# The seven block products of a weight chunk in another order, and the ring of staged rows in the order in which the rows end

## What was changed

In the new order the lower right weight block (block 3) is multiplied fourth in place of sixth, the upper right one (block 1) sixth in place of second, and each staged row gets its quarters in another order: the row of the second half is complete with the fifth product, that of the first half with the seventh. The two rows of a chunk change places in the ring. The loads of a chunk's weight blocks go in the order 2, 3, 0 and later 1 in place of 2, 0, 1 and later 3, and the waits follow. The number of products, copies, additions, loads and stores is as before.

```diff
-H_FORM = (0, 2, 5, 1, 4, 6, 3)
-W_BLOCK = (0, 1, 0, 2, 4, 3, 4)
-QUARTER = ((0, 0), (0, 0), (1, 0), (1, 1), (1, 1), (1, 0), (0, 1))
-COPIED, ADDED = {0: 1, 2: 2, 3: 3, 6: 4}, {1: 1, 4: 2, 5: 3}
-NEEDS_COPY = {1: 1, 4: 3, 5: 2}
+H_FORM = (0, 1, 5, 6, 4, 2, 3)
+W_BLOCK = (0, 2, 0, 3, 4, 1, 4)
+QUARTER = ((0, 0), (1, 1), (1, 0), (1, 0), (1, 1), (0, 0), (0, 1))
+COPIED, ADDED = {0: 1, 1: 2, 2: 3, 6: 4}, {3: 1, 4: 2, 5: 3}
+NEEDS_COPY = {3: 3, 4: 2, 5: 1}
...
-            row = stage[:, (2 * (c - CH_B) + half) % RING]
+            row = stage[:, (2 * (c - CH_B) + 1 - half) % RING]
...
                     sp.wait_ge(s_wl, c)
                 sp.dma_start(chunk_cols(wraw, c), wt[c - 1] if c else w_first).then_inc(s_wraw, 16)
-            def weight_blocks(x, blocks=(2, 0, 1, 3)):
+            def weight_blocks(x, blocks=(2, 3, 0, 1)):
                 for i in blocks:
-                    if x and i == 2:
-                        sp.wait_ge(s_wl, CH_U + N_FORM * (x - 1) + 4)
-                    elif x and i == 3:
-                        sp.wait_ge(s_wl, CH_U + N_FORM * (x - 1) + 6)
+                    if x and i:
+                        sp.wait_ge(s_wl, CH_U + N_FORM * (x - 1) + {2: 2, 3: 4, 1: 6}[i])
                     elif x:
                         sp.wait_ge(s_wsum, 4 * x + 4)
-                    sp.dma_start(w_blk[:, i], w_blocks[x, i]).then_inc(s_blk[i // 2], 16)
+                    sp.dma_start(w_blk[:, i], w_blocks[x, i]).then_inc(s_blk[0 if i == 1 else 1], 16)
             def stored(i):
...
                 if i % 2 == 0:
                     sp.wait_ge(s_ev, groups_done(c))
                 if c < CH_Z:
-                    sp.wait_ge(s_ed, added(c - CH_U, 5 if i % 2 else 1))
+                    sp.wait_ge(s_ed, added(c - CH_U, 4 if i % 2 else 5))
                 else:
-                    sp.wait_ge(s_ef, activations(c) + ADDED[5 if i % 2 else 1])
-                sp.dma_start(pt[i * P:(i + 1) * P, :], stage[:, i % RING]).then_inc(s_st[i % RING], 16)
+                    sp.wait_ge(s_ef, activations(c) + ADDED[4 if i % 2 else 5])
+                sp.dma_start(pt[i * P:(i + 1) * P, :], stage[:, (i ^ 1) % RING]).then_inc(s_st[(i ^ 1) % RING], 16)
             tile_cols = bc_d.rearrange("(n p) t -> p n t", p=P)
...
-                    weight_blocks(c - CH_U + 1, (2, 0, 1))
+                    weight_blocks(c - CH_U + 1, (2, 3, 0))
                 if 0 < k <= NT // 2:
                     early_stored(2 * k - 1)
                 if 0 < k < NT // 2:
                     early_loads(2 * k + 1)
                 if CH_U <= c < N_CHUNK - 1:
-                    weight_blocks(c - CH_U + 1, (3,))
+                    weight_blocks(c - CH_U + 1, (1,))
                 if k == 0:
                     early_loads(1)
                 if 0 <= k < NT // 2:
...
                 if p >= 3:
                     act.wait_ge(s_grp, PLAIN_GROUPS + p - 2)
-                if i in (2, 3, 4, 6):
-                    act.wait_ge(s_wsum, 4 * x + {4: 5, 3: 6, 2: 7, 6: 8}[i])
+                if i in (1, 2, 4, 6):
+                    act.wait_ge(s_wsum, 4 * x + {4: 5, 1: 6, 2: 7, 6: 8}[i])
+                elif i == 5:
+                    act.wait_ge(s_blk[0], 16 * (x + 1))
                 else:
-                    act.wait_ge(s_blk[W_BLOCK[i] // 2], 32 * (x + 1))
+                    act.wait_ge(s_blk[1], 48 * (x + 1))
...
-                if i in (0, 2) and c >= CH_B:
-                    old = 2 * (c - CH_B) + i // 2 - RING
+                if i in (0, 1) and c >= CH_B:
+                    old = 2 * (c - CH_B) + 1 - i - RING
                     if 0 <= old < KEPT_BLOCKS:
-                        act.wait_ge(s_bconv, (old ^ 1) + 1)
+                        act.wait_ge(s_bconv, old + 1)
                     elif old >= 0:
...
-                if i in (2, 5, 6):
-                    quarter_activated(x, {2: 1, 5: 4, 6: 5}[i])
+                if i in (4, 5, 6):
+                    quarter_activated(x, i - 1)
...
             def conv_first(n):
                 row, x = n ^ 1, CH_B - CH_U + n // 2
-                act.wait_ge(s_ed, added(x, 1 if n % 2 else 5))
+                act.wait_ge(s_ed, added(x, 5 if n % 2 else 4))
...
                 a11, a12, a21, a22, s = (w_blk[:, i] for i in range(5))
                 if n == 0:
-                    dve.wait_ge(s_blk[1], 32 * (x + 1))
+                    dve.wait_ge(s_blk[1], 48 * (x + 1))
                     if x:
                         dve.wait_ge(s_wl, CH_U + N_FORM * x)
                     ins = nv.tensor_tensor(s, a21, a22, ALU.add)
                 elif n == 1:
-                    dve.wait_ge(s_blk[0], 32 * (x + 1))
                     dve.wait_ge(s_wsum, 4 * x + 5)
                     ins = nv.tensor_tensor(a21, a11, a21, ALU.subtract)
                 elif n == 2:
...
                     pe.wait_ge(s_ed, added(x - 1, 5))
                 elif i == 1:
                     pe.wait_ge(s_ev, copied(x - 1, 6))
-                elif i in (3, 6):
+                elif i in (5, 6):
                     pe.wait_ge(s_ed, added(x, i - 2))
                 else:
                     pe.wait_ge(s_ev, copied(x, i - 2))
-                if x == 0 and i in (2, 3, 4, 5):
-                    pe.wait_ge(s_hl, 2 * NT + (2, 4, 1, 3)[i - 2])
+                if x == 0 and i in (1, 2, 3, 4):
+                    pe.wait_ge(s_hl, 2 * NT + (4, 2, 3, 1)[i - 1])
                 (wh, wl), (hh, hl) = wf[p % 3], hf[H_FORM[i]]
                 for k in range(KD // 2):
-                    ins = mm3(ps[(x + i) % 2], wh[:, k], wl[:, k], hh[:, k], hl[:, k], k == 0 and i in (0, 1, 3), k == KD // 2 - 1,
-                              goes_on=i in (2, 4, 5, 6))
+                    ins = mm3(ps[(x + i) % 2], wh[:, k], wl[:, k], hh[:, k], hl[:, k], k == 0 and i in (0, 1, 5), k == KD // 2 - 1,
+                              goes_on=i in (2, 3, 4, 6))
                 ins.then_inc(s_grp, 1)
 
             def bias_products():
```

More of the change, by code:

```diff
@@ L1345, in conv_first @@
                     act.wait_ge(s_bsq, min(n - 1, NQ))
-                nc.scalar.activation(co[:, n % 2], stage[:, row % RING], ACT.Copy, scale=b_cw[:, row, 3:4]).then_inc(s_bsilu, 1)
+                nc.scalar.activation(co[:, n % 2], stage[:, n % RING], ACT.Copy, scale=b_cw[:, row, 3:4]).then_inc(s_bsilu, 1)
             def conv_silu(n):
@@ L1785, in weight_sum @@
                 else:
-                    dve.wait_ge(s_blk[0], 32 * (x + 1))
+                    dve.wait_ge(s_blk[0], 16 * (x + 1))
                     dve.wait_ge(s_wl, CH_U + N_FORM * x + 5)
@@ L1877, in conv @@
                 dve.wait_ge(s_bsilu, conv_started(n))
-                raw, o = stage[:, row % RING], co[:, n % 2]
+                raw, o = stage[:, n % RING], co[:, n % 2]
                 for d in range(1, 4):
```

## The computation

```python
h = rmsnorm(x, norm_mix_g[l])
proj = jnp.einsum('btd,dn->btn', h, w_in[l])
(a_u, a_v, b_q, b_k, b_v, b_z, b_beta, b_alpha, c_q, c_k, c_v, gates) = jnp.split(proj, splits, axis=-1)
y_a = spatial_gating_mixer(a_u, a_v, a_w_s[l], a_b_s[l], a_ln_g[l], a_ln_b[l])
y_b = gated_deltanet_mixer(b_q, b_k, b_v, b_z, b_beta, b_alpha, b_conv_w[l], ...)
y_c = dilated_attention_mixer(c_q, c_k, c_v, rel_bias)
gates = jax.nn.sigmoid(gates.reshape(B, T, N_BRANCH, D))
merged = gates[:, :, 0] * (y_a @ w_branch[l, 0]) + gates[:, :, 1] * (y_b @ w_branch[l, 1]) + gates[:, :, 2] * (y_c @ w_branch[l, 2])
x = x + merged @ w_out[l]
x = x + hierarchical_moe(rmsnorm(x, norm_ffn_g[l]), ...)
```

## Where the time went without the edit

| what | before |
|---|---|
| median of three runs | 1901.19 us |
| profiled execution | 1902.41 us, span 1900.3 us, mean granted TensorE clock 0.985 |
| TensorE (PE) busy | 1826.3 us (96%) |
| VectorE (DVE) busy | 1340.1 us (71%) |
| ScalarE (ACT) busy | 1060.9 us (56%) |
| the products (lines 747 to 749 with hf and wf) | 120.9 to 917.0 us, 238 products |

### Profiler output for the unedited kernel

One profiled execution on the slowest core, in us unless ns is written; L12 is line 12 of the kernel. 1 busy time (PEld: TensorE's weight loads), 2 busy tenths in 40 slices (PEclk: granted clock), 3 DMA queues, 4 the chain that ended last, 5 costly groups with the idle time before them and its releaser, 6 DMA issues.

```text
span 1900.3 us, 27080 instructions
## 1 busy us (share of the span) xinstructions
PE 1826.3 (96%) x9326; PEld 1533.6 (81%) x9326; DVE 1340.1 (71%) x1787; ACT 1060.9 (56%) x1564; POOL 330.7 (17%) x493
## 2 busy tenths in 40 slices
PE   6999999999999999999999999989999999999984
PEld 6998887777888888888887788868888888888872
DVE  5468887676775656565565672469889888988965
ACT  5255555333445777775463122137877877877852
POOL 1000001003132324221001000012233223223210
PEclk9999999999999999999999999989999999999997
DMA  6323335998666555537757843268999999999956
GB/s 238 112 72 100 117 118 189 325 341 296 198 203 186 187 171 191 182 128 229 248 213 276 316 162 126 83 259 320 371 388 389 392 394 391 386 388 387 374 189 270
DMA packets 185130, 470.76 MB, mean 248 GB/s; under 512 B 29567, under 2 KB 59215, under 8 KB 183500
## 3 DMA queue, kind: packets, MB, share of 16 engines
q1 hardware_dynamic: 145708, 373.60, 53.6%
q0 software_dynamic: 28960, 77.04, 12.1%
q10 hardware_dynamic: 10368, 18.88, 2.8%
HBM read 380.61 MB, written 105.61 MB: 256 GB/s over the span
## 4 chain that ended last, share of the span: by engine, by line
PE 46%; DVE 3%; DMA 2%; ACT 1%; issue 1%; SPq 0%; POOL 0%; DVEq 0%; POOLq 0%; ACTq 0%
PE psum L747 12%; PE psum L749 12%; PE psum L748 12%; PE psum L3035 1%; DVE e_l L2418 1%; PE psum L2959 1%; PE psum L3057 1%; PE psum L3095 1%; PE psum L3096 1%; DMA y_raw<-y_scratch 1%; DMA br_l<-branch_low_scratch 1%; PE psum L2841 0%; PE psum L2815 0%; PE psum L2849 0%; PE psum L2715 0%
## 5 line engine op out<-in xcount | busy, mean ns | idle before, releaser
L2418 DVE TENSOR_TENSOR e_l<-e_raw,e_h 128x2048 fp32r<-128x2048 f32 x190 | 424.3, 2287 | 32.9 <-ACT e_h L1636 32.2
L747 PE MATMUL psum<-hf_h,wf_l 128*128 128x512 f32 x952 | 381.9, 401 | 14.7 <-DVE stage L1797 9.4
L1636 ACT CAST e_h<-e_raw 128x2048 fp32r<-128x2048 f32 x190 | 355.7, 1927 | 41.0 <-DMA e_raw<-in_w_e 35.1
L749 PE MATMUL psum<-hf_h,wf_h 128*128 128x512 f32 x952 | 372.7, 392 | 0.0
L748 PE MATMUL psum<-hf_l,wf_h 128*128 128x512 f32 x952 | 372.1, 391 | 0.0
L1767 DVE TENSOR_TENSOR wf_l<-w_blk,wf_h 128x512 fp32r<-128x512 f32 x238 | 163.6, 689 | 197.2 <-ACT wf_h L1282 196.7
L1282 ACT CAST wf_h<-w_blk 128x512 fp32r<-128x512 f32 x238 | 147.2, 622 | 153.7 <-PE psum L749 133.4
L747 PEld LDWEIGHTS psum<-hf_h,wf_l 128*128 128x128 f32 x952 | 179.8, 189 | 52.4 <-issue 18.4
L749 PEld LDWEIGHTS psum<-hf_h,wf_h 128*128 128x128 f32 x952 | 179.4, 188 | 38.8
L748 PEld LDWEIGHTS psum<-hf_l,wf_h 128*128 128x128 f32 x952 | 180.0, 189 | 34.4
L747 PE MATMUL psum<-e_h,xT_l 128*128 128x512 f32 x512 | 202.9, 396 | 1.4 <-DVE xT_l L2424 1.4
(11 more groups left out here) (420 smaller groups left out, 3361.7 us busy)
## 6 DMA issues: line engine op xcount, KB each, us to landing
e_raw<-in_w_e SPq DMA_DIRECT2D x192, 1024.0 KB, 9.7
w_blk<-in_w_blocks SPq DMA_DIRECT2D x136, 256.0 KB, 3.0
pt_scratch<-stage SPq DMA_DIRECT2D x52, 512.0 KB, 3.6
gate<-pt_scratch SPq DMA_DIRECT2D x24, 512.0 KB, 6.4
e_rows<-rows_scratch SPq DMA_DIRECT2D x8, 1280.0 KB, 9.4
h_scratch<-xn SPq DMA_DIRECT2D x16, 512.0 KB, 3.6
yg<-expert_rows SPq DMA_DIRECT2D x16, 512.0 KB, 9.7
c_all<-attention_scratch POOLq DMA_DIRECT2D x4, 1560.0 KB, 7.7
```

The lines of the kernel that those rows point to most:

```text
L747: nc.tensor.matmul(out_ap, ll, rh, start=first, stop=False, skip_group_check=goes_on)
L749: return nc.tensor.matmul(out_ap, lh, rh, start=False, stop=last, skip_group_check=goes_on)
L1636: nc.scalar.copy(e_h[:, c], e_raw[:, c]).then_inc(s_eh13 if c < 4 else s_eh2, 1)
L2418: nv.tensor_tensor(e_l[:, c], e_raw[:, c], e_h[:, c].bitcast(F32), ALU.subtract).then_inc(s_el13 if c < 4 else s_el2, 1)
```

## Measured

Change in run time: -0.73%.

The changed kernel took 1888.14 us (median of six runs, 1887.01 to 1889.27) against 1901.58 us (six runs, 1900.9 to 1903.46) of the kernel before: ratio 0.9927, 95% interval 0.9914 to 0.9940, so 13.4 us less. The profiled execution took 1889.03 us with a span of 1887.3 us and a mean granted clock of 0.986.

The account below looks back on a forecast made before the run. TensorE was taken to bound the kernel, so only its idle time, about 17 us with clock dips, could be won. 1901.2 - 6.6 - 6.5 + 1.5 = 1889.6 us, range 1884 to 1897.

Parts of the forecast that it names:

- The bound: In the products only TensorE's idle stretches can be won: 14.7 us of waits plus 2.7 us of clock dips.
- The cause: Lower right block, free two products earlier and no longer loaded last on SyncE, spares VectorE's 10.5 us of waits.
- The first term: ScalarE's copies claiming ring rows: TensorE's 5.3 us of waits and the first clock dip won, 6.6 us.
- The second term: TensorE's waits for VectorE's additions: about 60% of 9.4 us and of the second clock dip won, 6.5 us.
- The term given back: In the products, about 1.5 us lost again because three additions now stand together.
- The way to slower: Twelve gate chunks: next chunk's first copy meets a late row store; 26 us back, near 1916 us; slower 0.04.

Follow-up runs that it names:

- only the place late: Changed kernel with the lower right block's load behind the early DeltaNet loads, still let go after the fourth product's split: 1899.22 us, ratio 0.9981 to the kernel before.
- only the release late: Changed kernel with the lower right block's load ahead of the early loads but held until the sixth product's split: 1895.73 us, ratio 0.9967 to the kernel before.

## Afterwards

### Why the prediction came out right, and which of its terms did not

The change took 13.4 us (1901.58 to 1888.14 us, ratio 0.9927); 1889.6 us was forecast. The main cause is the lower right weight block, which arrives in time in chunks 15 to 19. In these chunks 13.7 us were saved, and with that block's load put back behind the early DeltaNet loads and behind the split of the sixth product the kernel took 1902.61 us against 1901.84 us before, so nothing of the gain was left. The early block is not enough by itself: moved ahead in the kernel before, it changed nothing (ratio 0.9999).

- **The bound.** The prediction said that only TensorE's idle time in the products could be won, 14.7 us of waits and 2.7 us of clock dips. The total stayed inside this bound: the products took 782.5 us in place of 797.0 us, TensorE's waits for staged rows fell from 14.7 to 4.5 us, and both dips (0.79 and 0.96 granted) went to 1.00 with the idle time. But about 3 us of the 14.5 us came from outside the two terms, 2.0 us of them out of TensorE's busy time (below). The dips were put too low, at 1.3 and 1.4 us, because their share was multiplied with busy time. In the kernel before each is 3.4 us at half the clock, 1.7 us. Length, busy us of TensorE, its weight loads, VectorE, ScalarE and GpSimd, granted clock, DMA share and GB/s:

```profile
312.27:315.68 3.41, 3.41 (x10) 2.62 (x9) 1.92 (x2) 3.39 (x4) 0.94 (x2) 0.50 0.24 77
465.87:469.28 3.41, 3.37 (x8) 2.73 (x9) 2.39 (x4) 0.62 (x1) 3.41 (x6) 0.50 0.68 161
```

- **The cause.** The prediction said that VectorE's 10.5 us of waits for the block, and its additions behind them, would go because the block is free earlier and goes out ahead of the early loads. Shown: the wait went from 10.5 us to none, and came back as 14.3 us with the block late, together with TensorE's wait for additions (9.4 us before, 1.5 us after, 9.6 us with the block late). Place and release count both: with only the place late the kernel was 0.19% under the time before, with only the release late 0.33%, with the full change 0.73%. The Trainium skill, "DMA: Bandwidth & Descriptors", section "Queues, rings and completion order", says that SyncE owns one ring on each of the 16 DMA engines and that each engine consumes descriptors in ring order. The traces agree: the blocks issued in chunks 15 to 17 of the kernel before, behind 1.8 MB of early loads, landed 7.6 to 8.7 us after their issue, and 2.7 to 2.9 us with that load alone moved ahead of them. The longest wait, in chunk 18, had no early load ahead of the block but a store of 512 KB and GpSimd's loads beside it; which of the two made it late is not separated.
- **The first term, mis-sized.** The prediction put 6.6 us on the copy that no longer waits for convolutions and row stores, 5.3 us of TensorE's waits and 1.3 us of a dip. The mechanism held (33.6 us of waits for convolutions went to none). But only 3.4 us of the 5.3 us lay in chunks 11 and 12, with the dip; 0.8 us lay in chunk 7, of which 0.6 us stayed, and 1.1 us, for a store, in chunk 15. Chunks 11 and 12 gave 4.1 us, and 1.0 us of it came back in the next chunk: there ScalarE's table loads (1.28 us each) stand ahead of a copy, and TensorE, now early, waits for it where before it came late anyway. ScalarE after the change:

```profile
317.65 1.28 ACT L1366 ACT_TABLE_LOAD   x1
...
319.34 1.28 ACT L1369 ACT_TABLE_LOAD   x1
...
320.80 0.57 ACT L1300 COPY stage<-psum 128x512 f32<-128x512 f32 x1
```

- **The second term, mis-sized.** It took 60% of the 9.4 us and of the second dip, 6.5 us, for the block, since the early loads would still crowd the queue. They did not keep the block late, and chunks 15 to 19 gave 13.7 us: TensorE's idle time there fell from 11.5 to 1.5 us and its busy time from 115.6 to 111.9 us. Of the idle time 8.3 us were waits for additions, and 0.5 us of these was left; 1.1 us was the wait behind a store that the first term had counted. The busy time lost the dip's 1.7 us; why another 2.0 us went stays open. With the block late 10.9 us of the 13.7 came back; the other 2.8 us stayed with the new ring and products.
- **The term given back, too small and put on the wrong cause.** The prediction gave back 1.5 us because three additions now stand together. TensorE's waits for additions are only 1.5 us in all; 3.6 us were given back elsewhere, 1.6 us in chunks 13 and 14 and 2.0 us in chunks 35 to 37. In chunk 37 the first copy ran at 884.8 us though its product had ended near 882 us; of its waits only that for a row's store, issued at 877.9 us, is left to explain this (inferred: the profile puts the wait down to TensorE). With the block's load late again, the profile does name that store there, with 4.0 us of ScalarE's wait and 2.3 us of TensorE's.
- **The way to slower.** The prediction named the claim on a row whose store is late in the gate chunks (26 to 37), at 26 us. It costs the changed kernel no more than the 2.0 us of chunks 35 to 37, but it is real: with the new ring on the old products, which complete the row later, the kernel took 1919.9 us, 0.91% more than before, and ScalarE waited 46.6 us for stores in place of 17.4 us, TensorE 13.8 us for copies in place of 5.3 us. The order of the products is what keeps this away.

The total came out near the forecast because one term was 2.5 us too high, another 7 us too low, and the part given back 2 us too low, counted by chunks (about 1 us more was lost ahead of the products, in the scatter of their start). That these errors cancelled is luck; where the time would come from was argued rightly. The gains also are not separable: with the block's load moved first in the kernel before, the wait that it removed came back as a wait for the ring (TensorE's waits for additions 4.6 us in place of 9.4 us, for copies 10.2 us in place of 5.3 us, in one execution 5.1 us above the median).

### What to carry to other kernels

A load's lateness is read from its issue on the queue, not from its size: find what stands ahead of it in the issuing engine's program, and give the last place to the operand that is wanted last. Where two orders depend on each other, as the order of products, loads and ring slots do here, each alone can be neutral or harmful: count for every slot the products between the end of its last use and its next claim before one is moved. Time won at a wait is partly paid at the next one on the same engine, so subtract the waits that the late arrival had hidden.

### What the runs showed of the hardware that was not expected

Issuing a DMA is not always short: on SyncE of the changed kernel the weight blocks' median was 0.33 us, but that of the early DeltaNet loads of 1280 KB (e_rows) was 3.11 us and one of the row stores took 3.81 us, and all that stands behind it in the program waits that long. In the stretch of the early loads, 340 to 480 us, block loads landed later than elsewhere (their median over the whole kernel is 3.0 us before and 3.3 us after), and even later after the change. From issue to landing, in that stretch of the kernel before and of the changed one:

```profile
DMA to landing us min/median/max: 3.3/6.5/11.1
```

```profile
DMA to landing us min/median/max: 4.6/7.8/12.0
```

The gain came although the median load was slower, since the lower right block, which VectorE wants first, fared better. In chunk 15 it went out 7.5 us after the chunk's first matmul in place of 16.3 us, and in chunks 15 to 19 it landed 4.6 to 7.6 us after its issue in place of 7.6 to 10.2 us.
